# A decoder step on one core: sample head pairs placed between full products, and the state-space norm computed in two regions of 512 and 80 columns

## The diff under test

Four things change at the end of the mixers. The gating, the squares and the weighting of the SSD output are done for columns 0 to 511 before the sample tile is computed, and for the 80 columns of the tail after it. The sum over the 512 columns stands on TensorE behind the first sample head pair, in one matmul per feature tile, into bank 5. The other three head pairs are separated by `project_gla(5)` and `project_gla(6)`. The roots and their reciprocals go by the two regions instead of by two halves.

```diff
+        full, tail = slice(0, 512), slice(512, T)
+        tail_squares = Lf[:, SH * P:SH * P + 4 * rows(4)].rearrange("p (j t) -> p j t", j=4)
...
@@ TensorE, tile 4
-                    for j in range(SH // 2):
-                        mm = sample_heads(j)
+                    sample_heads(0)
+                    for k in range(4):
+                        pe.wait_ge(sq_ready, norm_base[1] + k + 1)
+                        pe.matmul(bank[5][:, :], ones, sq[:, k % 2, full], start=(k == 0), stop=(k == 3)).then_inc(sq_used, 1)
+                    sample_heads(1)
+                    project_gla(TILES)
+                    sample_heads(2)
+                    project_gla(TILES + 1)
+                    mm = sample_heads(3)
...
@@ TensorE, behind the tiles
-            project_gla(TILES)
-            pe.wait_ge(y_copied, TILES)
-            norm_sum(1, 0)
-            norm_sum(1, 1)
-            project_gla(TILES + 1)
-            norm_sum(1, 2)
-            norm_sum(1, 3)
             project_gla(TILES + 2)
-            pe.wait_ge(normed, norm_base[1] + 4)
+            pe.wait_ge(sq_ready, norm_base[1] + 5)
+            for k in range(4):
+                mm = pe.matmul(bank[4][:, 0:rows(4)], ones, tail_squares[:, k, :], start=(k == 0), stop=(k == 3))
+            mm.then_inc(sq_used, 1)
+            pe.wait_ge(normed, norm_base[1] + 5)
...
@@ ScalarE
-            gated_square(0)
-            gated_square(1)
+            for k in range(4):
+                gated_square(k)
             copy_gla_out(TILES)
-            gated_square(2)
-            gated_square(3)
             copy_gla_out(TILES + 1)
-            norm_roots(1)
+            act.wait_ge(yz_ready, 5)
+            act.activation(tail_squares, mix[:, 4:8, tail], ACT.Square).then_inc(sq_ready, 1)
             copy_gla_out(TILES + 2)
+            act.wait_ge(sq_used, norm_base[1] + 5)
+            for region, total in ((full, bank[5][:, :]), (tail, bank[4][:, 0:rows(4)])):
+                act.activation(sq[:, 0, region], total, ACT.Sqrt, scale=1.0 / (4 * P), bias=eps).then_inc(root_ready, 1)
...
@@ VectorE, tile 4, before the wait for y_done
+                else:
+                    dve.wait_ge(proj_act, N_FEAT)
+                    dve.wait_ge(y_copied, 4)
+                    for j in range(4):
+                        dve.tensor_tensor(mix[:, 4 + j, full], mix[:, 4 + j, full], sz[:, j, full], ALU.mult).then_inc(yz_ready, 1)
+                    for j in range(4):
+                        dve.wait_ge(sq_ready, norm_base[1] + j + 1)
+                        dve.tensor_scalar(mix[:, 4 + j, full], mix[:, 4 + j, full], pp("ssd_w")[:, j:j + 1], None, ALU.mult
+                                          ).then_inc(normed, 1)
...
@@ VectorE, behind the tiles
-            for j in range(4):
-                dve.tensor_tensor(mix[:, 4 + j, :], mix[:, 4 + j, :], sz[:, j, :], ALU.mult).then_inc(yz_ready, 1)
+            dve.tensor_tensor(mix[:, 4:8, tail], mix[:, 4:8, tail], sz[:, :, tail], ALU.mult).then_inc(yz_ready, 1)
             dve.wait_ge(xw_ready, TILES)
             segment_rows(0)
             segment_rows(1)
+            dve.wait_ge(sq_ready, norm_base[1] + 5)
             for j in range(4):
-                dve.wait_ge(sq_ready, norm_base[1] + j + 1)
-                dve.tensor_scalar(mix[:, 4 + j, :], mix[:, 4 + j, :], pp("ssd_w")[:, j:j + 1], None, ALU.mult).then_inc(normed, 1)
+                ins = dve.tensor_scalar(mix[:, 4 + j, tail], mix[:, 4 + j, tail], pp("ssd_w")[:, j:j + 1], None, ALU.mult)
+            ins.then_inc(normed, 1)
```

More of the change, by code:

```diff
@@ L424, in build @@
         norm_src = [(h, KT), (mix, 4), (h, KT), (h, KT)]
-        norm_base = [0, KT, KT + 4, 2 * KT + 4]
+        norm_base = [0, KT, KT + 5, 2 * KT + 5]
         norm_par = {0: "norm1", 3: "final"}
         Lf = L[:, :, :, :].rearrange("p a h t -> p (a h t)")
+        full, tail = slice(0, 512), slice(512, T)
+        tail_squares = Lf[:, SH * P:SH * P + 4 * rows(4)].rearrange("p (j t) -> p j t", j=4)
         def square(m, k):
@@ L588, in _ @@
         def _(pe):
[L589 to L595, removed]
             def norm_total(m):
@@ L1224, in norm_roots @@
             def norm_roots(m):
-                n = norm_src[m][1]
-                act.wait_ge(sq_used, norm_base[m] + n)
+                act.wait_ge(sq_used, norm_base[m] + KT)
                 for y in range(2):
                     act.activation(sq[:, 0, y * HALF:(y + 1) * HALF], bank[4 + y][:, 0:HALF], ACT.Sqrt,
-                                   scale=1.0 / (n * P), bias=eps).then_inc(root_ready, 1)
+                                   scale=1.0 / (KT * P), bias=eps).then_inc(root_ready, 1)
             def from_pair(n, dst, func=ACT.Copy, scale=1.0, half=HALF):
@@ L1375, in gated_square @@
                     act.wait_ge(sq_used, norm_base[1] + k - 1)
-                act.activation(sq[:, k % 2, :], mix[:, 4 + k, :], ACT.Square).then_inc(sq_ready, 1)
-            gated_square(0)
-            gated_square(1)
+                act.activation(sq[:, k % 2, full], mix[:, 4 + k, full], ACT.Square).then_inc(sq_ready, 1)
+            for k in range(4):
+                gated_square(k)
             copy_gla_out(TILES)
-            gated_square(2)
-            gated_square(3)
             copy_gla_out(TILES + 1)
-            norm_roots(1)
+            act.wait_ge(yz_ready, 5)
+            act.activation(tail_squares, mix[:, 4:8, tail], ACT.Square).then_inc(sq_ready, 1)
             copy_gla_out(TILES + 2)
+            act.wait_ge(sq_used, norm_base[1] + 5)
+            for region, total in ((full, bank[5][:, :]), (tail, bank[4][:, 0:rows(4)])):
+                act.activation(sq[:, 0, region], total, ACT.Sqrt, scale=1.0 / (4 * P), bias=eps).then_inc(root_ready, 1)
             def split_q(n):
@@ L1549, in root @@
             def root(m):
-                for y in range(2):
+                for y, region in enumerate((full, tail) if m == 1 else (slice(0, HALF), slice(HALF, T))):
                     dve.wait_ge(root_ready, 2 * m + y + 1)
-                    rstd = sq[:, 0, y * HALF:(y + 1) * HALF]
+                    rstd = sq[:, 0, region]
                     link(dve.reciprocal(rstd, rstd))
@@ L1918, in _ @@
             dve.wait_ge(y_copied, TILES)
-            dve.wait_ge(proj_act, N_FEAT)
-            for j in range(4):
-                dve.tensor_tensor(mix[:, 4 + j, :], mix[:, 4 + j, :], sz[:, j, :], ALU.mult).then_inc(yz_ready, 1)
+            dve.tensor_tensor(mix[:, 4:8, tail], mix[:, 4:8, tail], sz[:, :, tail], ALU.mult).then_inc(yz_ready, 1)
             dve.wait_ge(xw_ready, TILES)
```

## The computation

```python
y = jnp.concatenate(ys, axis=1) + d_skip.astype(f32).reshape(SSD_GROUPS, SSD_REP)[..., None] * xs
y = rmsnorm(y.reshape(bsz, seq_len, SSD_INNER) * jax.nn.silu(z.astype(f32)), ssd_norm_w)
mix = jnp.concatenate([o_gla, y], axis=-1).astype(dtype)
out = mix @ w_out
```

## Baseline

| | |
|---|---|
| device time, median of 3 runs | 1935.12 us (1934.99 to 1935.25) |
| the profiled execution | 1939.63 us, span 1937.6 us |
| PE busy | 1913.1 us (99%) |
| DVE, ACT, POOL busy | 1193.3, 609.1, 1054.5 us |
| chain that ended last | PE 96%, DVE 3% |
| granted TensorE clock, mean | 0.99 |

### Its profile

The page is one execution under the profiler, slowest core; times in us unless marked ns, Lnnn a source line. Parts: engine busy times, 40 slices in busy tenths (PEclk is TensorE's granted clock), DMA queues, the critical chain, the costliest instruction groups (busy, mean ns, idle before and its releaser), DMA issues.

```text
span 1937.6 us, 27621 instructions
## 1 busy us (share of the span) xinstructions
PE 1913.1 (99%) x10369; PEld 1716.6 (89%) x10369; DVE 1193.3 (62%) x2251; ACT 609.1 (31%) x926; POOL 1054.5 (54%) x683
## 2 busy tenths in 40 slices
PE   8999999999999999999999999999999999999997
PEld 4688778779999999999999999999999999999996
DVE  3656216578987877884333431135777777777776
ACT  3403123233333242323233323233333333333333
POOL 0000002223587868888888888846666666666311
PEclk9999999999999999999999999999999999999999
DMA  4496131323355655665655657778999999999971
GB/s 158 139 334 200 33 92 34 116 105 100 124 116 136 123 131 121 129 129 135 129 124 123 132 121 183 176 222 302 317 324 325 333 322 330 317 331 326 332 263 51
DMA packets 237279, 365.11 MB, mean 188 GB/s; under 512 B 87777, under 2 KB 178418, under 8 KB 236530
## 3 DMA queue, kind: packets, MB, share of 16 engines
q1 hardware_dynamic: 163570, 294.40, 46.0%
q0 software_dynamic: 72448, 67.41, 17.1%
q10 hardware_dynamic: 1152, 1.84, 0.3%
HBM read 290.17 MB, written 73.38 MB: 188 GB/s over the span
## 4 chain that ended last, share of the span: by engine, by line
PE 96%; DVE 3%; ACT 0%; issue 0%; DMA 0%; SPq 0%; DVEq 0%; ACTq 0%
PE bank L1092 32%; PE bank L1179 32%; PE bank L1101 10%; PE bank L618 9%; PE bank L1036 2%; PE bank L1007 1%; PE bank L962 1%; PE bank L636 1%; PE bank L1083 1%; PE bank L950 1%; PE bank L724 1%; PE bank L1136 1%; PE bank L629 1%; PE bank L939 0%; PE bank L794 0%; DVE xn L1561 0%
## 5 line engine op out<-in xcount | busy, mean ns | idle before, releaser
L2200 POOL DMA_INDIRECT gates_scratch<-gate_val,gate_at x384 | 643.6, 1676 | 138.5 <-issue 115.5
L1179 PE MATMUL bank<-W,vsp 128*128 128x448 f32 x3072 | 623.1, 365 | 0.0
L1179 PEld LDWEIGHTS bank<-W,vsp 128*128 128x128 f32 x3072 | 577.2, 188 | 45.3
L1092 PE MATMUL bank<-xh,usp 128*128 128x448 f32 x2048 | 593.9, 366 | 0.0
L1092 PEld LDWEIGHTS bank<-xh,usp 128*128 128x128 f32 x2048 | 384.9, 188 | 30.3 <-issue 0.2
L1092 PE MATMUL bank<-xl,usp 128*128 128x448 f32 x1024 | 374.2, 365 | 0.0
L1973 DVE TENSOR_TENSOR usp<-ring,usp 128x1024 fp32r<-128x1024 f32 x120 | 144.5, 1221 | 329.0 <-ACT usp L1414 328.8
L2083 DVE TENSOR_TENSOR vsp<-ring,vsp 128x1024 fp32r<-128x1024 f32 x128 | 157.0, 1226 | 180.0 <-ACT vsp L1501 180.0
L2219 POOL DMA_INDIRECT picked<-in_v,row_index x128 | 149.1, 1165 | 186.0 <-DVE acc L2102 162.9
L2226 POOL DMA_INDIRECT hid_b<-own_hidden_scratch,hid_index x128 | 189.2, 1478 | 59.0 <-issue 38.7
L1092 PEld LDWEIGHTS bank<-xl,usp 128*128 128x128 f32 x1024 | 192.6, 188 | 14.1
(11 more groups left out here) (334 smaller groups left out, 1723.1 us busy)
## 6 DMA issues: line engine op xcount, KB each, us to landing
ring<-in_u SPq DMA_DIRECT2D x128, 512.0 KB, 3.9
ring<-in_v SPq DMA_DIRECT2D x128, 512.0 KB, 5.5
hidden_scratch<-gl SPq DMA_DIRECT2D x128, 224.0 KB, 2.0
xn<-hidden_scratch SPq DMA_DIRECT2D x128, 224.0 KB, 5.9
G<-gates_scratch SPq DMA_DIRECT2D x120, 224.0 KB, 4.9
gates_scratch<-zero SPq DMA_DIRECT2D x32, 768.0 KB, 8.9
ring<-in_wproj SPq DMA_DIRECT2D x36, 512.0 KB, 4.4
own_hidden_scratch<-glo SPq DMA_DIRECT2D x64, 128.0 KB, 1.7
```

Source lines behind the costliest of these rows:

```text
L1092: mm = pe.matmul(bank[b][:, 0:TA], w, src[:, k, 0:TA], start=(k == 0 and w is hi and src is xh), stop=(k == KT - 1 and w is lo))
L1179: mm = pe.matmul(bank[(k + 4) % 8][:, 0:TA], w, W[:, n % 4, z, :], start=(n == 0 and w is hi and z == 0), stop=(n == NE - 1 and w is lo))
L2200: pool.indirect_dma_start(gates_flat, bass.IndirectOffsetOnAxis(ap=gate_at[0:r, i, x:x + 1], axis=0), gate_val[0:r, i, hh, x - hh * TOPK:x ...
```

## Measured

Change in run time: +0.29%.

The changed kernel takes 1942.66 us (median of 7 executions, 1940.13 to 1943.11) against 1935.25 us of the kernel before, measured beside it. The ratio is 1.0029, with a 95% interval of 1.002 to 1.0038: 5.6 us slower, between 3.9 and 7.4. The medians lie 7.4 us apart and the means 5.2 us, since three of the seven executions of the kernel before took about 1939.3 us and the other four about 1935.1 us.

The account below looks back on a forecast made before the run. TensorE was taken to bound the kernel from the sample tile to the first SSD product; a 1.1 us later start and about 3 us of low clock gave +4.1 us, 1939.2 us, range 1935.0 to 1942.5.

Parts of the forecast that it names:

- The clock stays up when the pairs of 2.2 us stand between longer products: Sample tile's head pairs: 2.2 us pairs between products of about 4 us should keep the granted clock.
- The expected worth of 8.5 us: Head pairs and the product behind them: keeping the clock is worth about 8.5 us of TensorE's work, not expected to arrive.
- The pairs end at 348.6 us, 6 us later than before, and the weights land 14.3 us after that: Pairs end about 348.6 instead of 342.6; copies 2.7, issues 3.8, landing 7.8 us put the first SSD weights at 362.9.
- TensorE idles for some 9 us: Ahead of the first SSD product: TensorE finishes project_gla(7) and tail sum near 353.5, then idles some 9 us.
- The clock is low after the pause and costs about 3 us: Behind TensorE's pause: the clock is at 1.2 GHz again, and about 3 us are lost while it returns.
- The first SSD product starts 1.1 us later than before, the sum is +4.1 us, and the time 1939.2 us: First SSD product starts at 362.9 instead of 361.8, 1.1 us later; with about 3 us of low clock, +4.1 us.
- later start: First SSD product: waiting for its weights, it starts 1.1 us later than the 361.8 us of before.
- Nothing is given back by VectorE: In this stage VectorE waited for TensorE, so it gives back nothing: 0 us in the sum.

## Looking back

### Why the forecast had the right sign and mechanism, and where it was too small

The main cause of the slower time: the products put between the head pairs make the last SSD output copy come later, the reload of `h` and the weights of the SSD half of `w_out` wait for that copy, and TensorE stands for 9.3 us until the weights land and then loses about 2.5 us more to the low clock behind that pause. That is more than the change gains by keeping the clock among the head pairs (5.2 us against an execution near the median): 9.3 and 2.5 less 5.2 are 6.6 us, where the stretch from the first pair to the first product of the expert query grew by 6.9 us. The reload is issued 23.3 us after the first pair began; in the kernel before it was 14.4 us in one profiled execution and 17.0 us in the other, and there TensorE did not wait for the weights (in the second of the two they landed from 357 us on, and TensorE came to them at 361.6 us). With the other three pairs put together again the kernel took 1936.36 us instead of 1942.66. The "first SSD product" below is `project_ssd(0)`, the first product that needs those weights.

- *The clock stays up when the pairs of 2.2 us stand between longer products.* Right: the granted clock was 1.00 from 326 to 356 us, and the pairs and products took 2.2 and 4.2 us. The expected worth of 8.5 us is right against the profiled execution of the kernel before (5.5 in the pairs, 3.0 in the product behind them), but not against the usual one, as said below.
- *The pairs end at 348.6 us, 6 us later than before, and the weights land 14.3 us after that.* Right against the execution that the forecast was worked out from: the four pairs took 20.7 us from the start of the first to the end of the last where they took 14.3, and the first SSD product started 14.4 us behind them, at 362.26. The 14.3 was 2.7 us for the copies, 3.8 us for issuing the reload of `h`, and 7.8 us for the first weights to land behind it.
- *TensorE idles for some 9 us.* Right: 9.29 us, and 9.01 us in a second profile. It is the weights that it waits for: with the first two blocks of them loaded ahead of that copy TensorE went on without a pause there, and the kernel took 1936.74 us instead of 1942.66.
- *The clock is low after the pause and costs about 3 us.* Right, with 2.5 us for the 3: with the pause filled with products whose result is not used the first SSD product took 4.22 us instead of 6.70, and the kernel 1940.27 us, 2.4 us less.
- *The first SSD product starts 1.1 us later than before, the sum is +4.1 us, and the time 1939.2 us.* This step failed. The profile that the forecast was worked out from is of an execution that took 1939.63 us, where the median of the kernel before is 1935.12 us. In that execution the clock was low for some 17 us in the stage, and its first SSD product, 33.3 us after the first pair began, was taken as the usual place. In an execution of 1935.46 us the clock was low for about 10 us, and the product began 30.1 us after the first pair did; in the changed kernel it was 35.0 and 34.8 us. So the term "later start" is 4.7 to 5.0 us against the usual execution, not 1.1, and the time that the clock could win back is 5.2 us (2.9 in the pairs, 2.3 in the product behind them), not 8.5. The +4.1 us was a sum against the 1939.63 us execution and was added to the median. Against that execution it came out near, though its 361.8 us for the old start of the first SSD product stands at 361.63 in the trace: from the first pair to the first product of the expert query the profiles show 80.1 us for the change and 76.6 us for it, 3.5 us more. Against the execution near the median it is 80.1 less 73.2, 6.9 us (5.0 up to the first SSD product, 1.9 behind it), and the medians differ by 7.4 us.
- *How near the total came.* That +4.1 us lies near the 5.6 us of the ratio is in part luck: the ratio takes in executions of the kernel before of both kinds, near 1935 and near 1939 us. The median of the changed kernel, 1942.66 us, lies just above the stated range of 1935.0 to 1942.5 us; 1935.12 us times the ratio is 1940.7 us, within it.
- *Nothing is given back by VectorE.* Right for the change. It was a limit of its own only once the weights came early: then VectorE waited for the reloaded `h` and GpSimd's first addition to it, TensorE waited 3.8 us for VectorE, and the clock fell there instead (the product behind took 5.90 us). That is why removing the wait for weights won 5.9 us and not the 15 or so hoped for. No run removes both waits while the pairs stay apart, so what the higher clock would be worth without them is open.

Why the clock falls at another place in another execution, and with it why the kernel before has executions near 1935 and near 1939 us, is not settled by these runs. The Trainium skill, in "TensorE: Matmul & The Clock Gate", section "What's actually happening", says that the monitor behind the clock gate runs free of the kernel, so that the place of a change depends on how the two lie in time. The two profiles of the kernel before (second pair at 2.3 us in one and 3.4 in the other, same instructions) agree with that, but do not show it.

### What to carry to other kernels

Before work is put in front of a step, look at what that step's end releases, transfers above all: here keeping the clock among four head pairs was worth 5.2 us against an execution near the median, and the products put between them held back a reload and the weights queued behind it, for a pause of 9 us. Where the profiled execution's time lies well off the median (1939.63 against 1935.12 us here), its low-clock stretches need not be the usual ones; either forecast against that execution alone, or say by how much the difference to the median could change each term. A wait that is taken away shows its value only up to the next one that hangs on the same event.

### What the runs showed of the hardware

- Around the sample tile the same instructions had the low clock for about 10 us in one execution and 17 in another; the executions of the kernel before gather near 1935 us and near 1939 us (six at 1934.6 to 1935.5 and four at 1939.2 to 1939.5 in one set of ten). Of the 4.2 us between the two profiled ones 3.4 lie in this stage.
- Ten products of 512 columns, 8.6 us of work in the place of the 9.3 us pause, kept the granted clock at 1.00 (2.4 GHz). With the weights loaded first the clock fell within a wait of 3.8 us (360.7 to 364.5 us): it was at 0.76 in the stretch from 362 to 364 us and at 0.50 in the next, and the product behind took 5.90 us instead of 4.15.
- With the weights loaded first, VectorE's multiplication `H<-H,ecb`, with both inputs in SBUF, took 1.92 us while GpSimd added into `h`, and the same operation on `Hsm` 0.69 us when GpSimd was done; `H<-H,bank`, with one input in PSUM, took 0.69 us while GpSimd was still adding. GpSimd's additions took 1.7 us each there (10.11 us for six), against 1.4 us in the changed kernel (8.39 us for six). The Trainium skill, in "SBUF — State Buffer", section "SBUF: two separate sides", says that GpSimd and a VectorE operation with two inputs in SBUF take turns on a shared pair of ports, and that the one that comes second waits for the whole operation of the other. The trace agrees: 1.92 less 0.69 is 1.2 us, within the 1.4 us that one of GpSimd's additions takes.
